# Prompt attention: probability tiles turned in pairs, behind the scores and the value products of the pair two places back

### What does this kernel compute?

```python
def masked_softmax(s, mask):
    p = jax.nn.softmax(jnp.where(mask, s, NEG), axis=-1)
    return jnp.where(mask, p, 0.0)
...
    p_s = masked_softmax(s_s.reshape(B, T, G, I, n_sel * SLC_BLOCK), mask_s)...   # selected blocks
    o_s = jnp.einsum('btginp,bgtnpd->btgid', p_s.astype(vg.dtype), vg)
...
    p_w = masked_softmax(s_w, mask_w)                                             # sliding window
    o_w = jnp.einsum('btgiw,bwgd->btgid', p_w.astype(vw.dtype), vw)
    o = gg[..., 0:1] * o_c + gg[..., 1:2] * o_s + gg[..., 2:3] * o_w              # o_c: compressed
```

### What does the change do?

The tiles of a batch are listed as pairs (a last single one where the count is odd). For each pair, TensorE now issues the scores that belong to both tiles, then the value products of the pair two places back, then the eight turnings of both tiles. Before, it went tile by tile: scores, four turnings, and behind every second tile the value products of the pair whose second tile lies three tiles back. ScalarE's and VectorE's lists follow the same order: ScalarE makes its copies of a pair ahead of all exponentials of the pair, VectorE its copies behind all biased scores of the pair, and `out_part` and `out_sum` come at the pair behind which the last product of the batch before is issued.

```diff
+    pairs = [xs for xs in ([x - 1, x] if t[1] % 2 else [x] if x + 1 in first_tile else [] for x, t in enumerate(tiles))
+             if xs]
...
         @block.tensor
...
-            for x, (b, n, _) in enumerate(tiles):
-                for s in steps_at(b, n):
-                    (scores_win_cmp if s % 2 else scores_slc)((b + 1) * HG + s // 2)
-                turn(x)
-                pv(pv_tiles(x - LAG))
-            for x in range(len(tiles) - LAG, len(tiles)):
-                pv(pv_tiles(x))
+            for i, xs in enumerate(pairs):
+                for x in xs:
+                    b, n, _ = tiles[x]
+                    for s in steps_at(b, n):
+                        (scores_win_cmp if s % 2 else scores_slc)((b + 1) * HG + s // 2)
+                if i > 1:
+                    pv(pairs[i - 2])
+                for x in xs:
+                    turn(x)
+            pv(pairs[-2])
+            pv(pairs[-1])
...
         @block.scalar
...
-            for x, (b, n, _) in enumerate(tiles):
-                if x % 2 == 0:
-                    evacuate(x)
-                if b and n == LAG - 1:
-                    out_part(b - 1)
-                for s in steps_at(b, n):
...
+            for i, xs in enumerate(pairs):
+                for x in xs:
+                    if x % 2 == 0:
+                        evacuate(x)
+                if i > 1 and tiles[pairs[i - 2][-1]][0] < tiles[pairs[i - 1][0]][0]:
+                    out_part(tiles[pairs[i - 2][-1]][0])
+                for x in xs:
+                    b, n, _ = tiles[x]
+                    for s in steps_at(b, n):
...
         @block.vector
...
-                if x % 2:
-                    evacuate(x)
-                if b and n == LAG - 1:
-                    out_sum(b - 1)
...
+                for x in xs:
+                    if x % 2:
+                        evacuate(x)
+                if i > 1 and tiles[pairs[i - 2][-1]][0] < tiles[pairs[i - 1][0]][0]:
+                    out_sum(tiles[pairs[i - 2][-1]][0])
```

More of the change, by code:

```diff
@@ L1786, in values_of @@
         return k.rows[:, kt, r:r + HD]
[L1788 to L1795, removed]
     with nc.Block() as block:
@@ L1977, in _ @@
             scale_slc(3)
-            for x, (b, n, _) in enumerate(tiles):
-                if x % 2 == 0:
-                    evacuate(x)
-                if b and n == LAG - 1:
-                    out_part(b - 1)
-                for s in steps_at(b, n):
[L1984 to L1989, removed]
+            for i, xs in enumerate(pairs):
[7 more added lines that the diff above has]
+                    for s in steps_at(b, n):
+                        u = (b + 1) * HG + s // 2
+                        (exp_win_cmp if s % 2 else exp_slc)(u)
+                        if s == 6:
+                            scale_slc(u - 2)
+                    if n == factors_at(b) and b + 1 < NBAT:
+                        scale_slc((b + 2) * HG - 1)
             out_part(NBAT - 1)
@@ L2071, in _ @@
             factors(3)
[L2072 to L2077, removed]
-                if x % 2:
-                    evacuate(x)
-                if b and n == LAG - 1:
-                    out_sum(b - 1)
-                if n == factors_at(b) and b + 1 < NBAT:
-                    factors((b + 2) * HG - 1)
+            for i, xs in enumerate(pairs):
+                for x in xs:
+                    b, n, _ = tiles[x]
+                    for s in steps_at(b, n):
+                        u = (b + 1) * HG + s // 2
+                        (biased_win_cmp if s % 2 else biased_slc)(u)
+                        if s == 5:
+                            factors(u - 1)
+                for x in xs:
+                    if x % 2:
+                        evacuate(x)
+                if i > 1 and tiles[pairs[i - 2][-1]][0] < tiles[pairs[i - 1][0]][0]:
+                    out_sum(tiles[pairs[i - 2][-1]][0])
+                for x in xs:
+                    b, n, _ = tiles[x]
+                    if n == factors_at(b) and b + 1 < NBAT:
+                        factors((b + 2) * HG - 1)
             k.sample.fill_rows(k, dve, link)
```

### Where does the old version spend its time?

One profiled execution on the slowest core, in us unless ns is written; L12 is line 12 of the kernel. 1 busy time (PEld: TensorE's weight loads), 2 busy tenths in 40 slices (PEclk: granted clock), 3 DMA queues, 4 the chain that ended last, 5 costly groups with the idle time before them and its releaser, 6 DMA issues.

```text
span 2004.9 us, 34289 instructions
## 1 busy us (share of the span) xinstructions
PE 1906.5 (95%) x13738; PEld 1732.3 (86%) x13738; DVE 1179.6 (59%) x2127; ACT 825.5 (41%) x1645; POOL 423.9 (21%) x413
## 2 busy tenths in 40 slices
PE   6999999987899998898899999999999999999997
PEld 6999999986566654656899999999999999999997
DVE  6997966165676664433333366866666666545734
ACT  4233332355777772223322255533333333334533
POOL 2454422111775763323000013000000000000000
PEclk8999999997899998999899999999999999999999
DMA  6455532101001016555633334222322222742234
GB/s 204 138 170 182 160 130 89 47 16 48 1 1 40 4 32 200 181 170 154 184 85 87 88 96 133 65 85 76 86 75 85 76 85 77 273 162 68 88 116 141
DMA packets 212781, 210.48 MB, mean 105 GB/s; under 512 B 22902, under 2 KB 180828, under 8 KB 207311
## 3 DMA queue, kind: packets, MB, share of 16 engines
q1 hardware_dynamic: 200119, 158.22, 26.2%
q0 software_dynamic: 7104, 39.46, 5.8%
q10 hardware_dynamic: 5400, 10.61, 1.7%
HBM read 173.98 MB, written 38.43 MB: 106 GB/s over the span
## 4 chain that ended last, share of the span: by engine, by line
PE 49%; DVE 1%; issue 0%; ACT 0%; ACTq 0%; DVEq 0%
PE banks L3657 22%; PE banks L89 13%; PE banks L3673 11%; PE banks L3733 2%; PE banks L3617 0%; PE banks L3692 0%; PE banks L3699 0%; DVE x_rstd_cols L3343 0%; DVE o_w_l L3290 0%; PE banks L3587 0%; DVE x_square_sums L3334 0%; ACT o_w_h L3068 0%; ACT final_square L3191 0%; DVE mixed_parts L3361 0%; DVE ffn_w_l L3368 0%
## 5 line engine op out<-in xcount | busy, mean ns | idle before, releaser
L3657 PE MATMUL banks<-mixed_parts,ffn_w_h 128*128 128x264 f32 x2464 | 400.9, 284 | 0.0
L3657 PEld LDWEIGHTS banks<-mixed_parts,ffn_w_h 128*128 128x128 f32 x2464 | 341.8, 188 | 0.0
L3657 PE MATMUL banks<-mixed_parts,ffn_w_l 128*128 128x264 f32 x1232 | 252.9, 284 | 0.7 <-DVE x1T L3434 0.7
L3673 PE MATMUL banks<-mixed_parts,ffn_w_h 128*128 128x264 f32 x1232 | 199.6, 284 | 0.0
L3657 PEld LDWEIGHTS banks<-mixed_parts,ffn_w_l 128*128 128x128 f32 x1232 | 192.7, 188 | 0.9 <-issue 0.9
L3673 PEld LDWEIGHTS banks<-mixed_parts,ffn_w_h 128*128 128x128 f32 x1232 | 170.1, 188 | 0.0
L89 PE MATMUL banks<-fm_hT_h,fm_w_l 128*128 128x352 f32 x648 | 147.7, 337 | 0.8 <-DVE hT_l L918 0.8
L680 POOL TENSOR_TENSOR fm_w_l<-fm_raw,fm_w_h 128x512 fp32r<-128x512 f32 x54 | 96.6, 1790 | 219.0 <-ACT fm_w_h L754 218.8
L89 PE MATMUL banks<-fm_hT_h,fm_w_h 128*128 128x352 f32 x648 | 141.1, 326 | 0.0
L89 PE MATMUL banks<-hT_l,fm_w_h 128*128 128x352 f32 x648 | 141.0, 326 | 0.0
L3673 PE MATMUL banks<-mixed_parts,ffn_w_l 128*128 128x264 f32 x616 | 125.8, 286 | 1.9 <-DVE mixed_parts L3377 1.9
(11 more groups left out here) (541 smaller groups left out, 4100.4 us busy)
## 6 DMA issues: line engine op xcount, KB each, us to landing
ffn_raw<-in_w_ffn_in_dram SPq DMA_DIRECT2D x44, 512.0 KB, 5.2
act_copy<-ffn_act_rows SPq DMA_DIRECT2D x44, 264.0 KB, 2.2
mixed<-act_copy SPq DMA_DIRECT2D x44, 264.0 KB, 5.7
fm_raw<-in_w_in_dram SPq DMA_DIRECT2D x44, 256.0 KB, 3.1
ffn_down_raw<-in_w_ffn_out_dram SPq DMA_DIRECT2D x10, 1024.0 KB, 5.1
early_w_raw<-in_w_in_dram SPq DMA_DIRECT2D x32, 256.0 KB, 3.0
merge_raw<-in_w_in_dram SPq DMA_DIRECT2D x32, 256.0 KB, 2.9
merge_raw<-in_w_o_dram SPq DMA_DIRECT2D x32, 256.0 KB, 3.0
```

Of the source, the lines that this page charges most:

```text
L3657: mm = pe.matmul(ps[:, bank + h, 0:HC], w[:, kt, :], m.mix_r[m.cell(h, kt)][:, m.MIX[name], part, :], start=(fresh and kt == 0 and j == 0) ...
L3673: mm = pe.matmul(ps[:, 2 * j + c, 0:HC], w[g % NSLOT][:, j, :], x[:, c, :], start=(kt == 0 and n3 == 0), stop=(kt == FT - 1 and n3 == 2))
```

### What were the times without the change?

| | |
|---|---|
| median of 3 runs | 2007.97 us (2006.92 to 2013.99) |
| the profiled execution's own time | 2007.01 us |
| its span | 2004.9 us |
| first and last turning in the span | 506.1 and 757.6 us |
| PE busy over the span | 1906.5 us (95%) |
| turnings (L1907), busy, count | 89.1 us, 592 |
| value products (L1919) | 264 of 128 rows, 32 of 63 rows, all groups with two records a tile |

### Did it help?

Run time went up by 1.3%.

The changed kernel took 2036.24 us (median of 4 runs, 2025.66 to 2042.41), the kernel before beside it 2009.22 us: a ratio of 1.0131, with a 95% interval of 1.0106 to 1.0157. It is slower. Its profiled span is 2035.6 us against 2004.9 us.

A forecast was written before the change was run, and what follows sets the result against it. The prediction took TensorE to bound the prompt attention. Savings of 7 us from steps and up to 2 us from waits, against 3 us lost in short batches, made 6 us off 2004.9 us likeliest: 2002 us, range 1993 to 2012 us.

The forecast's parts named there:

- The saving: Prompt attention on TensorE: turnings running into scores instead of a product save 0.13 us on each of 53 pairs, 7 us.
- The step from a score to a product: TensorE going from scores to a value product: not in the profile rows, estimated at 0.05 us or a little more.
- the turnings that open a batch: TensorE at a batch's start: a product ahead covers the turning's wait; with products waiting longer behind copies, up to 2 us.
- the term of 3 us for bunched scores and late copies in short batches: Short batches: up to eight scores in a row go at VectorE's pace, its copies behind them; a loss of 3 us.
- one stretch of long batches: Prompt attention, 590 to 620 us: TensorE 29.94 us busy of 30 at full clock, other engines 22 us or less.
- The strongest way to the other side: Batch ends: TensorE waits about 1 us at each of 15, step into product no cheaper; 2021 us; slower given 0.10.

### Why was the prediction wrong?

**The main cause.** In the eight short batches (3 to 9 tiles) the pairwise order bunches the scores of the next batch, and puts ScalarE's and VectorE's copies, and the two reads that free PSUM bank 7 at a batch end (ScalarE's `out_part`, then VectorE's `out_sum`), behind more work than those engines do in the time TensorE needs for a pair. With the change in those eight batches alone the kernel was 0.99% slower (0.83% to 1.16%, about 20 us), of 1.31% for the whole change; in the traces the stretches with short batches took 26.2 us more, where the whole change adds 27.95 us to the stage. In that run TensorE waited 10.8 us in five waits for `out_sum` and 12.5 us for VectorE's row maxima; the kernel before has 1.4 and 5.9 us. In the longest wait of the changed kernel, 3.41 us in a batch of 5 tiles, ScalarE was busy for 3.36 us and VectorE for 3.29 us, with these reads and with work of the next batch.

**The second part.** In the long batches the two reads of bank 7 stood behind the pair's other copies, 0.63 to 1.08 us of wait at a batch end in the trace of the changed kernel between 610 and 690 us. With these two reads moved ahead of the pair's copies in all batches, the loss of the whole change fell from 1.31% to 0.68%, and the seven long batches in a row took 140.66 us instead of 145.80 us, half of what the stage gained; the other half (2.79 and 2.49 us) came from the stretches with the short batches.

**The saving was real, and a little smaller than forecast.** The prediction put 0.13 us on each of 53 pairs with scores, 7 us in all, from steps between kinds of matmul. A pair with both kinds of scores went from 3.90 to 3.78 us, and with the two reads ahead the seven long batches, with 32 pairs that have scores, became 3.11 us shorter: 0.10 us a pair on average. With the order kept to the long batches and the two reads ahead, the kernel took 0.26% less than the one before (0.10% to 0.42%). The step from a score to a product, which the prediction had to estimate at 0.05 us, costs 0.10 us more than the step from a score to a turning (0.21 against 0.11 us). The prediction also gave up to 2 us to the turnings that open a batch: their 4.3 us of waits for VectorE's scaled scores are gone in the changed kernel, but no run separates what that gave back from the new waits. In the short batches no saving showed through the waits.

**The step that failed** is the term of 3 us for bunched scores and late copies in short batches. With the change in the short batches alone it measured about 20 us. The prediction read TensorE's hold on the stage from one stretch of long batches, 29.94 us busy of 30, and took it for the whole stage; its 3 us were worked out from no row. The short batches were another regime already before the change: from 500 to 530 us TensorE was busy 23.89 of 30 us at a granted clock of 0.78. There an item that moves later in ScalarE's or VectorE's list soon holds up TensorE.

**The strongest way to the other side** was named with the right place and nearly the right sum for one of its terms: TensorE waiting 1 us at each of 15 batch ends, 2021 us in all. The waits for bank 7 came to 16.2 us in 12 batch ends, though unevenly, up to 3.41 us in the batch of 5 tiles. What it lacked are the waits for VectorE's row maxima, 13.5 us instead of 5.9 us, and the clock, which was left out altogether: the stage spent some 29 us more at 1.2 GHz (about 44 against 15 us, by the mean granted clock). In that state a product group takes 1.90 us instead of 1.01 us. How the 28 us divide between waits and clock was not separated by a run. In the traces TensorE's idle time in the stage grew by 18 us, as its waits did (11.6 to 29.7 us), and its busy time by 10 us for the same work; 29 us at half the clock cost at most 15 us, which covers those 10 us and the saving of some 3 us.

**The order of the lists explains why the reads of bank 7 could not come sooner.** In the batch of 5 tiles near the end, the last products of the batch before were issued by 754.87 us, and ScalarE's read, which VectorE's has to follow, ended at 757.40 us. Yet VectorE's read started only at 758.63 us, behind the factor of the softmax, two biased scores and a copy that stand ahead of it in its list, with no gap between them. The Trainium skill, in "TensorE: Matmul & The Clock Gate", section "Architectural detail: the array is 16× 32×32, not 1× 128×128", says that ScalarE and VectorE work their queues strictly in order; this trace agrees, with the 1.23 us from 757.40 to 758.63 us in which VectorE did the earlier items of its list first.

**Neither half of the change is to blame alone.** With the lists of ScalarE and VectorE changed and TensorE's order kept, the kernel was 0.72% slower; with TensorE's order changed and the lists kept, 1.74%. The second is worse than both together: ahead of the biased scores of a pair's second tile VectorE's list then holds a copy or `out_sum`, which wait for something that TensorE does only later, and TensorE's waits for row maxima came to 31.4 us.

### What carries over to other kernels?

Before reordering a software pipeline, read the stage at its shortest iterations too: a window in which one engine is full says nothing about a window in which three engines take turns, and it was there that the time was lost here. When work is grouped in larger units, look for the item that another engine needs earliest (here the two reads that free an accumulator bank) and put it at the head of the group, not at its end. A change of order that gains 0.1 us a pair is best confined to the iterations that are long enough to hide what it delays.

### What did the runs show of the hardware?

Not expected was how much time at the lower clock comes with waits of this size: about 44 us of the stage instead of 15 us. The wait of 2.89 us that ends at 531.69 us and the one of 3.41 us that ends at 759.38 us are both followed by a product at the lower level (granted clock 0.50, and 1.91 and 1.90 us to the next start), while the eight turnings ahead of the first had run at the full clock (1.00 from 527.71 to 528.80 us). The timeline of the changed kernel near the end of the stage shows the same kinds of group at both levels:

```profile
775.61 1.98 PE L1913 MATMUL banks<-probsT,token_rows 128*64 128x512 f32 x4
777.52 1.97 PE L1901 MATMUL banks<-ident,scores 128*128 128x128 f32 x8
779.42 1.13 PE L1913 MATMUL banks<-probsT,token_rows 128*64 128x512 f32 x4
780.48 1.09 PE L1901 MATMUL banks<-ident,scores 128*128 128x128 f32 x8
781.50 1.08 PE L1913 MATMUL banks<-probsT,token_rows 128*64 128x512 f32 x4
```

The granted clock is 0.50 from 775.61 to 779.42 us and 1.00 from 779.60 to 782.50 us. From start to start, the products take 1.91 us and then 1.06 us, the eight turnings 1.90 us and then 1.02 us. Turnings follow the clock as products do. And the step off the turnings costs less when a score comes next than when a product does: eight took 0.84 us ahead of scores (631.83 to 632.67 us in the changed kernel) and 1.02 us ahead of products (780.48 to 781.50 us), both at the full clock.
